# Two normalised transformer blocks on one core: how the mean square of the new x is formed, and in what shape each stage's first jobs run

## The chip, the cores and the metric

The kernel runs on one core of one Trainium2 chip. The metric is the device time of one execution in microseconds (us); the profiler's trace covers one execution. The activations are 256 tokens of 2048 features, the weights are fp32 in HBM, each read once.

## The reference, cut to what matters

```python
def rmsnorm(x, w):
    y = x * lax.rsqrt(jnp.mean(x * x, axis=-1, keepdims=True) + EPS)
    return y * w
# first block
h = rmsnorm(x, mix_pre_w) * (1 + sc_m) + sh_m
y = hybrid_mixer(h, ...)                     # ends in @ w_out
x = x + g_m * rmsnorm(y, mix_post_w)         # boundary 1
h = rmsnorm(x, ffn_pre_w) * (1 + sc_f) + sh_f
y = conv_ffn(h, ...)                         # w_up, causal conv, silu(g) * val, w_down
x = x + g_f * rmsnorm(y, ffn_post_w)         # boundary 2
# second block
h = rms_norm(x, norm1_w) * (1 + scale1) + shift1
proj = h @ w_in; ...; merged = sigmoid(g_a) * y_a + sigmoid(g_b) * y_b
x = x + gate1 * (merged @ w_o)               # boundary 3
h2 = rms_norm(x, norm2_w) * (1 + scale2) + shift2
x = x + gate2 * (jnp.square(jax.nn.relu(h2 @ w_ff1)) @ w_ff2)
# mod = silu(c) @ w_mod + b_mod gives sh, sc, g of a block (96 tiles of 128 features each)
```

## The kernel before, in words

Everything is held transposed: feature tiles of 128 partitions by T = 256 tokens. X has 16 such tiles; H is the stage's input, 16 tiles of 512 columns: 256 rounded to fp32r (the high part) and 256 of the rest (the low part).

A **job** makes one output tile: 16 (or 11, or 8) weight tiles of 128x128 along the features. The raw weights of a job come by one DMA into one of four `raw` buffers. They are cut into two **units** of 8 (6 and 5 for "down"). ScalarE rounds a unit into WH (L599), VectorE takes the rest into WL (L881); there are four units of space (NUNIT). TensorE does two matmuls per weight tile (L395, L396): WH against both parts of H, 512 columns, and WL against the high part, 256 columns, both into one PSUM bank of four (PM). When a job is done, ScalarE copies the second half of the bank out (`low_half`, L606) and VectorE adds the two halves (`take`, L907).

The program is a list of **slots**, one job each, that each engine walks in its own order: in slot s TensorE runs the job, ScalarE and VectorE make the units of the next one and finish the jobs of the slots before (`behind`, by a lag of 1 to 4). `STREAM` is the order of the loads on SP's queue: the jobs' weights, with **adaptive tiles** between them (`mod`, L889: VectorE multiplies a 128x2048 tile of w_mod or w_ada_2 with the activated c in `cb` and sums it). `spread` says how many of these go behind how many jobs. When the 96 tiles of the first block are done, GpSimd's queue loads c_2 into cb (L1338), and ScalarE applies Silu to it (L858) at the start of slot `AT_C2`, one behind the slot of the last of these tiles.

The stages are: small, conv and r (8 jobs) from H, "out" (16 jobs), then boundary 1; "up" and "down" in four groups, boundary 2; proj, aup, ga, gb with bup, "wo", boundary 3; ff1 and ff2. The first two jobs of a stage run side by side on TensorE, since each H tile is made as they go.

At boundaries 1 and 2 (`AT_NORM1`, `AT_NORM2`) this happens, with y ready in 16 tiles: the squares of y have been added up on VectorE (`add_square`, L932) into one tile, TensorE sums it over the partitions (`y_sum`, L409), ScalarE makes rstd by Ln and Exp (`to_rstd`, L609, L610, each with a table load). Then for 16 tiles GpSimd (even) and VectorE (odd) scale y and add it to X (L1308, L1313, L1260, L1267), ScalarE squares X (L615), and TensorE sums the squares (L404). A second Ln and Exp give X's rstd, and GpSimd or VectorE scale X by it (L1301, L1222), ScalarE rounds it to H (L621), VectorE takes the rest (L916). At boundary 3 the squares of X are already added up during "wo", so there is one Ln and Exp.

Of the kernel before, what the change touches and what calls it, by code (L numbers as in the profile page):

```python
# [40 lines left out]
CUT = {16: (8, 8), 11: (6, 5), 8: (8,)}  # L41


def jobs_of(kind, table, ids, nk=16, g=0):
    return [Job(kind, i, (table, g, i) if g >= 0 and table in ("w_down", "w_ff2_2") else (table, i), nk, g) for i in ids]
# [3 lines left out]
J_SMALL = [Job("small", i, ("w_in", i), 16) for i in SMALL_IDS]  # L49
J_CONV = [Job("conv", base + i, ("w_in", base + i), 16) for i in range(8) for base in (8, 16, 0)]  # L50
J_R = [Job("r", i, ("w_in", 40 + i), 16) for i in range(8)]
J_OUT = [Job("out", i, ("w_out", i), 16) for i in range(16)]


def up_group(g):
    return [Job("up", half + i, ("w_up", half + i), 16, g) for i in range(11 * g, 11 * g + 11) for half in (0, 44)]


def down_group(g):
# [3 lines left out]
J_FFN = (up_group(0) + up_group(1) + down_group(0) + up_group(2) + down_group(1) + up_group(3)  # L63
         + down_group(2) + down_group(3))
J_PROJ = [Job("proj", i, ("w_in_2", i), 16) for i in range(32)]
J_AUP = [Job("aup", i, ("w_a_up_2", i), 8) for i in range(16)]
J_GA = [Job("ga", i, ("w_in_2", 32 + i), 16) for i in range(16)]
J_GB = [j for i in range(16) for j in (Job("gb", i, ("w_in_2", 48 + i), 16), Job("bup", i, ("w_b_up_2", i), 8))]
J_WO = [Job("wo", i, ("w_o_2", i), 16) for i in range(16)]


def ff1_group(g):
    return [Job("ff1", i, ("w_ff1_2", i), 16, g) for i in range(16 * g, 16 * g + 16)]


def ff2_group(g):
# [3 lines left out]
J_FF2 = (ff1_group(0) + ff1_group(1) + ff2_group(0) + ff1_group(2) + ff2_group(1) + ff1_group(3)  # L80
         + ff2_group(2) + ff2_group(3))

JOBS = J_SMALL + J_CONV + J_R + J_OUT + J_FFN + J_PROJ + J_AUP + J_GA + J_GB + J_WO + J_FF2
INDEX = {id(j): n for n, j in enumerate(JOBS)}
UNITS_OF, UNIT_PARTS = [], []
for _n, _j in enumerate(JOBS):
    UNITS_OF.append([])
    _k = 0
    for _nk in CUT[_j.nk]:
        UNITS_OF[_n].append(len(UNIT_PARTS))  # L90
        UNIT_PARTS.append((_n, _k, _nk))
# [9 lines left out]
SLOTS = slots_of(J_SMALL + J_CONV + J_R, True) + [[]] * 3  # L101
SLOTS += slots_of(J_OUT, False) + [[]] * DRAIN
AT_NORM1 = len(SLOTS)
SLOTS += slots_of(J_FFN, True) + [[]] * DRAIN
AT_NORM2 = len(SLOTS)
SLOTS += slots_of(J_PROJ + J_AUP + J_GA, True)
AT_GB = len(SLOTS)
SLOTS += slots_of(J_GB, False) + [[]] * 2
SLOTS += slots_of(J_WO, False) + [[]] * DRAIN
AT_NORM3 = len(SLOTS)  # L110
SLOTS += slots_of(J_FF2, True) + [[]] * DRAIN
NSLOT = len(SLOTS)
SLOT_OF = {n: s for s, ns in enumerate(SLOTS) for n in ns}


UNIT_ENDS, JOB_ENDS = {}, {}
_at = 0
for _ns in SLOTS:
    for _which in range(len(CUT[JOBS[_ns[0]].nk]) if _ns else 0):
        for _n in _ns:  # L120
            _at += 1
            UNIT_ENDS[UNITS_OF[_n][_which]] = _at
            JOB_ENDS[_n] = _at


def spread(jobs, mods):
    out, at = [], 0
    for k, j in enumerate(jobs):
        out.append(("job", INDEX[id(j)]))
        while at < len(mods) and (at + 1) * len(jobs) <= (k + 1) * len(mods):  # L130
            out.append(("mod",) + mods[at])
            at += 1
    return out


def spread_behind(jobs, mods):
    return [("job", INDEX[id(jobs[0])])] + spread(jobs[1:], mods)
# [49 lines left out]
def build(nc, A, out):
    with ExitStack() as ctx:
# [20 lines left out]
        ones = sb("ones", [128, 128])  # L209
# [6 lines left out]
        lnb = sb("lnb", [128, T])  # L216
        sqa = sb("sqa", [128, T])
# [1211 lines left out]
```

## Time and profile before

| | us |
|---|---|
| median of 3 runs (2641.29 to 2645.98) | 2642.9 |
| the profiled execution, its own time | 2637.47 |
| its span in the trace | 2636.2 |
| TensorE busy | 2470.9 |
| VectorE busy | 2071.4 |
| ScalarE busy | 1283.6 |
| GpSimd busy | 125.0 |
| mean granted TensorE clock | 0.975 of full |

The span runs from the first to the last instruction, the own time has the launch with it. A row of the timeline gives start, length, engine, source line, operation, output and inputs by name, and in brackets how long the engine was idle before it and which instruction released it. Matmul lengths overlap; what a matmul costs is read from start to start.

### The profile page before, as it was taken

The numbers are of one execution on the slowest core, as the hardware profiler recorded it, in microseconds if no ns is written. First come the engines' busy times: TensorE is split into PE (matmuls) and PEld (weight loads), VectorE is DVE, ScalarE is ACT, GpSimd is POOL, SyncE is SP. The second block draws the span as 40 slices with busy tenths as digits, with TensorE's granted clock in tenths as the row PEclk, the third lists the DMA queues.
The fourth block names the chain that finished last, engine by engine and source line by source line (L and its number), as shares of the span: only waits on it lengthen the run. The fifth ranks groups of instructions, "written<-read, shape, count | busy, mean of one in ns | idle before, by whom it ended". The sixth has DMA issues, their size and how long they took to land.

```text
span 2636.2 us, 36120 instructions
## 1 busy us (share of the span) xinstructions
PE 2470.9 (94%) x13998; PEld 2145.6 (81%) x13998; DVE 2071.4 (79%) x2766; ACT 1283.6 (49%) x1898; POOL 125.0 (5%) x99
## 2 busy tenths in 40 slices
PE   1498999889989999999899999999999999999999
PEld 1387788778878888888688888888788888888888
DVE  7979998799978899899887746777688756656655
ACT  3354455564444444444645556655554444444443
POOL 2104300020000000000200000000010000000000
PEclk7699999999999999999999999999999999999999
DMA  9986678747767878778666754576668755555554
GB/s 382 354 309 231 247 305 332 296 160 270 267 230 272 297 259 322 279 253 316 221 263 238 272 193 176 192 256 255 224 226 302 270 183 188 190 192 192 187 183 142
DMA packets 97403, 654.05 MB, mean 248 GB/s; under 512 B 10816, under 2 KB 13248, under 8 KB 25936
## 3 DMA queue, kind: packets, MB, share of 16 engines
q1 hardware_dynamic: 96192, 647.54, 67.0%
q10 hardware_dynamic: 896, 3.15, 0.3%
q8 instruction: 111, 1.82, 0.3%
q0 software_dynamic: 144, 1.05, 0.1%
q14 instruction: 60, 0.49, 0.1%
HBM read 649.60 MB, written 2.10 MB: 247 GB/s over the span
## 4 chain that ended last, share of the span: by engine, by line
PE 83%; DVE 9%; issue 3%; ACT 2%; DMA 1%; POOL 1%; SPq 0%; ACTq 0%; DVEq 0%; POOLq 0%
PE PM L395 54%; PE PM L396 28%; DVE WL L881 2%; DVE raw L889 2%; DMA raw<-in_w_mod 1%; DVE H L916 1%; ACT WH L599 1%; POOL X L1313 0%; DVE QK L1107 0%; DVE tmps L1222 0%; DVE D L1113 0%; PE PS L490 0%; DMA cb<-in_c 0%; PE PS L501 0%; POOL Y L1308 0%
## 5 line engine op out<-in xcount | busy, mean ns | idle before, releaser
L395 PE MATMUL PM<-H,WH 128*128 128x512 f32 x4240 | 1502.5, 398 | 112.2 <-DVE WL L881 81.7
L599 ACT CAST WH<-raw 128x1024 fp32r<-128x1024 f32 (+1 forms) x882 | 886.2, 1012 | 996.0 <-PE PM L396 898.1
L881 DVE TENSOR_TENSOR WL<-raw,WH 128x1024 fp32r<-128x1024 f32 (+1 forms) x882 | 1029.9, 1186 | 426.5 <-ACT WH L599 425.5
L396 PE MATMUL PM<-H,WL 128*128 128x256 f32 x4240 | 1192.7, 281 | 0.0
L395 PEld LDWEIGHTS PM<-H,WH 128*128 128x128 f32 x4240 | 803.1, 189 | 303.4 <-DVE WL L881 57.8
L396 PEld LDWEIGHTS PM<-H,WL 128*128 128x128 f32 x4240 | 809.0, 191 | 0.6 <-issue 0.5
L889 DVE CUSTOM_DVE_ANT_0 raw<-raw,cb 128x2048 f32<-128x2048 f32 x192 | 447.1, 2336 | 16.5 <-DMA strict<-in_mats 14.1
L395 PE MATMUL PM<-FC,WH 128*128 128x512 f32 x1024 | 358.7, 393 | 0.0
L396 PE MATMUL PM<-FC,WL 128*128 128x256 f32 x1024 | 285.8, 279 | 0.0
L395 PE MATMUL PM<-FB,WH 128*128 128x512 f32 x704 | 246.9, 393 | 0.8 <-DVE WL L881 0.8
L395 PEld LDWEIGHTS PM<-FC,WH 128*128 128x128 f32 x1024 | 191.9, 187 | 45.8
L606 ACT COPY tmps<-PM 128x256 f32<-128x256 f32 x457 | 165.0, 362 | 79.4 <-PE PM L396 79.4
L396 PE MATMUL PM<-FB,WL 128*128 128x256 f32 x704 | 196.5, 279 | 0.0
L396 PEld LDWEIGHTS PM<-FC,WL 128*128 128x128 f32 x1024 | 191.9, 187 | 0.0
L395 PEld LDWEIGHTS PM<-FB,WH 128*128 128x128 f32 x704 | 131.9, 187 | 32.9 <-issue 1.4
L396 PEld LDWEIGHTS PM<-FB,WL 128*128 128x128 f32 x704 | 131.9, 187 | 0.0
L395 PE MATMUL PM<-YAB,WH 128*128 128x512 f32 x256 | 91.4, 396 | 0.6 <-DVE WL L881 0.6
L395 PE MATMUL PM<-Y,WH 128*128 128x512 f32 x256 | 89.7, 393 | 0.0
L395 PE MATMUL PM<-MG,WH 128*128 128x512 f32 x256 | 89.6, 393 | 0.0
L396 PE MATMUL PM<-YAB,WL 128*128 128x256 f32 x256 | 71.8, 280 | 0.0
L396 PE MATMUL PM<-Y,WL 128*128 128x256 f32 x256 | 71.4, 279 | 0.0
L396 PE MATMUL PM<-MG,WL 128*128 128x256 f32 x256 | 71.4, 279 | 0.0
(239 smaller groups left out, 1637.8 us busy)
## 6 DMA issues: line engine op xcount, KB each, us to landing
raw<-in_w_ff SPq DMA_DIRECT2D x128, 1024.0 KB, 4.8
raw<-in_w_in SPq DMA_DIRECT2D x113, 1024.0 KB, 5.1
raw<-in_w_mod SPq DMA_DIRECT2D x96, 1024.0 KB, 5.7
raw<-in_w_ada SPq DMA_DIRECT2D x96, 1024.0 KB, 5.1
raw<-in_w_up SPq DMA_DIRECT2D x88, 1024.0 KB, 5.1
raw<-in_w_down SPq DMA_DIRECT2D x64, 704.0 KB, 5.7
raw<-in_w_out SPq DMA_DIRECT2D x16, 1024.0 KB, 5.6
raw<-in_w_o SPq DMA_DIRECT2D x16, 1024.0 KB, 4.8
```

The lines of the kernel that those rows point to most:

```text
L395: PE.matmul(P[:, :], WH[:, us, k * 128:(k + 1) * 128], rhs, start=(kk == 0), stop=False)
L396: mm = PE.matmul(P[:, T:2 * T], WL[:, us, k * 128:(k + 1) * 128], rhs[:, 0:T], start=False, stop=(kk == j.nk - 1))
L599: S.copy(WH[:, u % NUNIT, 0:nk * 128], raw[:, i % NRAW, k0 * 128:(k0 + nk) * 128]).then_inc(s_hi, 1)
L606: S.copy(tmps[:, n % NBANK, :], bank(n)[:, T:2 * T]).then_inc(s_low, 1)
L881: V.tensor_tensor(WL[:, u % NUNIT, 0:nk * 128], raw[:, i % NRAW, k0 * 128:(k0 + nk) * 128], WH[:, u % NUNIT, 0:nk * 128].bitcast(F32), ALU ...
L889: V.tensor_tensor_reduce(w, w, cb[:, :], 1.0, 0.0, ALU.mult, ALU.add, mods[:, which, tile:tile + 1]).then_inc(s_mod, 1)
L916: V.scalar_tensor_tensor(out=H[:, i, T:2 * T], in0=t, scalar=eff[:, 16 + i:17 + i], in1=H[:, i, 0:T].bitcast(F32), op0=ALU.add, op1=ALU.su ...
```

## The change

- At boundaries 1 and 2 the mean square of the new x = x + z (z = g * rstd * y with weights) is put together from three sums: of y^2, of (g y)^2 and of x (g y), with S(x^2) of the old x kept in SX: S(x_new^2) = S(x^2) + 2 rstd S(x g y) + rstd^2 S((g y)^2). ScalarE and VectorE form the terms for each tile when the job that makes y is done, and add up 768 columns instead of 256. At the boundary TensorE sums over the partitions, VectorE does four steps of 256 columns (`mean_square`), ScalarE makes rstd2.
- X is then made tile by tile while H is made (`make_h`), on VectorE alone. GpSimd has no part between the stages.
- The first eight jobs after each boundary run side by side, weight tile by weight tile: a load brings two k-tiles for the eight jobs (rows of 256 columns from eight places), and the accumulators are the eight quarters of the two PS buffers, cleared by matmuls with zero weights (`clear`). Their outputs are worked off a few slots later (`openings`).
- These jobs, "out", "wo" and the last "down" group are FOLDED: high and low part are summed in the same 256 columns of PSUM, by three matmuls of 256 columns for each weight tile. They need no `low_half` and no `take`.
- The order of the jobs and of the adaptive tiles changes: FFN is 8 opening "up" jobs, then 36 "up", 16 "down" and so on; r has 10 adaptive tiles among 8 loads (6 before); 16 of the second block's go from FFN to later stages; AT_C2 is two slots later; the load of w_pool is on GpSimd's queue.
- ScalarE does the first tap of the FFN's convolution (VectorE before). Divisors of the means are in the matrix `mean` (1/2048) instead of in Ln's scale.

```diff
-STREAM += spread(J_SMALL[2:], _mm1[0:12]) + spread(J_CONV, _mm1[12:30]) + spread(J_R, _mm1[30:36])
-STREAM += spread(J_OUT[0:15], _mm1[36:48]) + spread(J_OUT[15:], [])
...
+STREAM += spread(L_SMALL[2:], _mm1[0:12]) + spread(L_CONV, _mm1[12:30]) + spread(L_R, _mm1[30:40])
+STREAM += spread(L_OUT[0:13], _mm1[40:48]) + spread(L_OUT[13:] + O_UP, [])
+STREAM += spread(L_FFN[0:40], mod_tiles(0, 80)) + spread(L_FFN[40:44], [])
...
-        AT_C2 = next(s for s in range(NSLOT) if (0, 95) in MODS_AT[s]) + 1
+        AT_C2 = next(s for s in range(NSLOT) if (0, 95) in MODS_AT[s]) + 3
...
+def opening_loads(table, jobs):
+    return [add_load((table, p), [[(INDEX[id(j)], k) for j in jobs] for k in (2 * p, 2 * p + 1)]) for p in range(8)]
...
+            def run_tile(n, kk, wh, wl):
+                j = JOBS[n]
+                rhs, ends = operand(j, kk), kk == j.nk - 1
+                if n in FOLDED:
+                    if n in OPENING:
+                        ends = ends and OPENING[n] % 2 == 1
+                    PE.matmul(acc(n), wh, rhs[:, 0:T], start=(kk == 0 and n not in OPENING), stop=False)
+                    PE.matmul(acc(n), wh, rhs[:, T:2 * T], start=False, stop=False)
+                    return PE.matmul(acc(n), wl, rhs[:, 0:T], start=False, stop=ends)
+                PE.matmul(bank(n)[:, :], wh, rhs, start=(kk == 0), stop=False)
+                return PE.matmul(bank(n)[:, T:2 * T], wl, rhs[:, 0:T], start=False, stop=ends)
...
+            def clear(half):
+                for c in range(2):
+                    PE.matmul(PS[half][:, c * 512:(c + 1) * 512], strict[:, 0:1].broadcast_to([128, 128]), cb[:, 0:512],
+                              start=True, stop=False)
...
+            def y_sums(use):
+                PE.wait_ge(s_yadd, 15 * (use + 1))
+                PE.matmul(S0, mean[:, :], ST[use][:, 0, :], start=True, stop=False)
+                PE.matmul(S23, mean[:, :], ST[use][:, 1:3, :].rearrange("p q t -> p (q t)"), start=True, stop=False)
+                PE.wait_ge(s_ysq, 16 * (use + 1))
+                PE.matmul(S0, mean[:, :], SQ[use][:, 1, 0, :], start=False, stop=True).then_inc(s_ysum, 1)
+                PE.wait_ge(s_yz, 16 * (use + 1))
+                PE.wait_ge(s_xz, 16 * (use + 1))
+                PE.matmul(S23, mean[:, :], SQ[use][:, 1, 1:3, :].rearrange("p q t -> p (q t)"), start=False,
+                          stop=True).then_inc(s_ysum, 1)
...
+                if s == AT_NORM1:
+                    PE.wait_ge(s_gact, 25)
+                    y_sums(0)
+                    clear(1)
+                    PE.wait_ge(s_u, 1)
+                    clear(0)
```

On ScalarE, `make_h` and what comes ahead of it at boundaries 1 and 2; on VectorE, `make_h` from its first three tiles on; GpSimd's end:

```diff
+            def make_h(use):
+                units = opening_of(use)
+                for i in range(16):
+                    S.wait_ge(s_td, 16 * use + i + 1)
+                    round_h(tmps[:, i % 4, :], i)
+                    if i + 2 < 16:
+                        round_unit(units[i + 2])
...
+                    S.wait_ge(s_ysum, 2 * use + 1)
+                    to_rstd(rstd, S0)
+                    load_ln()
+                    S.wait_ge(s_u, use + 1)
+                    to_rstd(rstd2, SX[:, :])
...
+                for i in range(3):
+                    gated(i)
+                    if i:
+                        new_x(i - 1, own[0] - 1)
+                new_x(2, own[0])
+                V.wait_ge(s_eff, (EFF_S1, EFF_S2, EFF_S3)[use])
+                V.wait_ge(s_rstd, (3, 5, 6)[use])
+                scaled(0)
+                scaled(1)
+                for i in range(16):
+                    if i:
+                        scaled(i + 1)
+                    V.wait_ge(s_hh, 16 * (use + 1) + i + 1)
+                    rest_h(tmps[:, i % 4, :], i)
+                    gated(i + 3)
+                    if i + 2 < 16:
+                        rest_unit(units[i + 2])
+                    new_x(i + 3, own[0])
...
-            add_y(0, lambda i: y_out[i])
-            h_tiles(1, lambda i: y_out[i])
...
+            G.wait_ge(s_h, 48)
+            G.dma_start(AT[:, 0:2048], A["w_pool_2"]).then_inc(s_wp, 16)
+            G.dma_start(invc, A["inv_count"].broadcast_to([128, 4, T])).then_inc(s_wp, 16)
```

How the instructions move, in the order in which an engine issues them. TensorE at boundary 1, before: the last "out" matmuls, the sum of y^2, sixteen sums of x^2, and the first "up" job (WH is 512 wide, WL 256).

```order
L395 MATMUL PM<-Y,WH 128x512
L396 MATMUL PM<-Y,WL 128x256
L409 MATMUL PS<-sqa,ones 128x256
L404 MATMUL PS<-tmps,ones 128x256 x16
L395 MATMUL PM<-H,WH 128x512
L396 MATMUL PM<-H,WL 128x256
```

The same place in the changed kernel (D and VN hold the terms of the three sums, cb with a zero column of strict clears the accumulators):

```order
L487 MATMUL PM<-Y,WH 128x256
L488 MATMUL PM<-Y,WH 128x256
L489 MATMUL PM<-Y,WL 128x256
L519 MATMUL PS<-D,mean 128x256
L520 MATMUL PS<-D,mean 128x512
L522 MATMUL PS<-VN,mean 128x256
L525 MATMUL PS<-VN,mean 128x512
L508 MATMUL PS<-cb,strict 128x512 x4
L487 MATMUL PS<-H,WH 128x256
L488 MATMUL PS<-H,WH 128x256
L489 MATMUL PS<-H,WL 128x256
```

The sixteen sums of x^2 are gone, two more sums of y and four clearing matmuls are there, and each weight tile has three matmuls.

VectorE at the same boundary in the changed kernel, from the four steps of `mean_square` to the second H tile (H is the rest of an H tile, QK is y, WL the rest of a unit):

```order
L1423 TENSOR_TENSOR SX<-SX,tmps 128x256
L1431 SCALAR_TENSOR_TENSOR QK<-QK,eff,rstd 128x256 x2
L1438 TENSOR_TENSOR X<-X,QK 128x256
L1431 SCALAR_TENSOR_TENSOR QK<-QK,eff,rstd 128x256
L1438 TENSOR_TENSOR X<-X,QK 128x256 x2
L1444 SCALAR_TENSOR_TENSOR tmps<-X,eff,rstd 128x256 x2
L1077 SCALAR_TENSOR_TENSOR H<-tmps,eff,H 128x256
L1431 SCALAR_TENSOR_TENSOR QK<-QK,eff,rstd 128x256
L1043 TENSOR_TENSOR WL<-raw,WH 128x1024
L1438 TENSOR_TENSOR X<-X,QK 128x256
L1444 SCALAR_TENSOR_TENSOR tmps<-X,eff,rstd 128x256
L1077 SCALAR_TENSOR_TENSOR H<-tmps,eff,H 128x256
```

Three X tiles are made before the first H tile; from then on VectorE issues five instructions for each H tile: scale, rest, gate, rest of a unit, add.

VectorE in the r stage of the changed kernel (L1050 is an adaptive tile, two rows each):

```order
L1043 TENSOR_TENSOR WL<-raw,WH 128x1024 x2
L1074 TENSOR_TENSOR Y<-QK,Y 128x256
L1146 SCALAR_TENSOR_TENSOR QK<-PF,cols,QK 128x256
L1068 TENSOR_TENSOR QK<-PM,tmps 128x256
L1050 ISA raw,mods<-raw,cb 128x2048
L1050 ISA mods 128x1
L1050 ISA raw,mods<-raw,cb 128x2048
L1050 ISA mods 128x1
```

A slot of the r stage had one adaptive tile or none; now it has one, and two slots of the stage have two.

## Rows read from the trace of the kernel before

**Rows 1.** The page, busy time, share of the span and instructions of each engine.

```profile
PE 2470.9 (94%) x13998; PEld 2145.6 (81%) x13998; DVE 2071.4 (79%) x2766; ACT 1283.6 (49%) x1898; POOL 125.0 (5%) x99
```

**Rows 2.** Timeline at boundary 1: start us, us, engine, line, operation [idle before].

```profile
517.56 0.28 PE L396 MATMUL PM<-Y,WL 128*128 128x256 f32 x1
...
539.08 0.47 ACT L609 ACTIVATE lnb<-PS,eps 128x256 f32<-128x256 f32 x1
...
540.87 0.42 ACT L610 ACTIVATE rstd<-lnb 128x256 f32<-128x256 f32 x1
541.38 1.04 DVE L1222 SCALAR_TENSOR_TENSOR tmps<-X,eff,rstd 128x256 f32<-128x256 f32 x1 [2.28 <-ACT rstd L610]
...
543.44 0.77 PE L395 MATMUL PM<-H,WH 128*128 128x512 f32 x1 [4.92 <-DVE H L916]
...
558.06 0.47 PE L395 MATMUL PM<-H,WH 128*128 128x512 f32 x1 [0.72 <-DVE WL L881]
```

**Rows 3.** Timeline of TensorE at boundaries 2 and 3.

```profile
1292.90 0.28 PE L396 MATMUL PM<-FB,WL 128*128 128x256 f32 x1
...
1319.61 0.77 PE L395 MATMUL PM<-H,WH 128*128 128x512 f32 x1 [4.92 <-DVE H L916]
...
1334.22 0.47 PE L395 MATMUL PM<-H,WH 128*128 128x512 f32 x1 [0.72 <-DVE WL L881]
...
1904.71 0.28 PE L396 MATMUL PM<-MG,WL 128*128 128x256 f32 x1
...
1916.51 0.77 PE L395 MATMUL PM<-H,WH 128*128 128x512 f32 x1 [8.41 <-DVE H L916]
...
1930.17 0.39 PE L395 MATMUL PM<-H,WH 128*128 128x512 f32 x1
```

**Rows 4.** Timeline where ScalarE waits for c_2 in the FFN stage.

```profile
764.49 0.08 DVE L889 DVE_READ_ACCUMULATOR2_ANT mods<- 128x1 f32 x1
...
768.80 0.28 PE L396 MATMUL PM<-H,WL 128*128 128x256 f32 x1
...
771.98 1.91 ACT L858 ACTIVATE cb<-cb 128x2048 f32<-128x2048 f32 x1 [12.58 <-DMA cb<-in_c]
...
776.22 0.77 PE L395 MATMUL PM<-H,WH 128*128 128x512 f32 x1 [7.15 <-DVE WL L881]
...
782.02 0.40 PE L395 MATMUL PM<-H,WH 128*128 128x512 f32 x1
```

**Rows 5.** Matmuls at full clock: timeline, one line's records, the chain.

```profile
2050.02 0.39 PE L395 MATMUL PM<-H,WH 128*128 128x512 f32 x1
...
2050.36 0.39 PE L395 MATMUL PM<-H,WH 128*128 128x512 f32 x1
...
L448 PEld LDWEIGHTS PS<-Q,K x16: 188/192/192, 214.6 to 216.3; 128*128 128x128 f32 x16
L448 PE MATMUL PS<-Q,K x16: 272/275/275, 214.7 to 216.4; 128*128 128x128 f32 x16
...
1429.99 3.43 PE PS L501 x8
```

**Rows 6.** Timeline of VectorE in the r stage.

```profile
420.49 2.28 DVE L889 CUSTOM_DVE_ANT_0 raw<-raw,cb 128x2048 f32<-128x2048 f32 x1
...
422.70 2.36 DVE L881 TENSOR_TENSOR WL<-raw,WH 128x1024 fp32r<-128x1024 f32 x2
424.97 0.42 DVE L913 TENSOR_TENSOR Y<-QK,Y 128x256 fp32r<-128x256 f32 x1
425.31 0.48 DVE L977 SCALAR_TENSOR_TENSOR QK<-PF,cols,QK 128x256 f32<-128x256 f32 x1
425.70 0.42 DVE L907 TENSOR_TENSOR QK<-PM,tmps 128x256 f32<-128x256 f32 x1
```

**Rows 7.** Busy us by stretch, PE, PEld, DVE, ACT, POOL; clock, DMA share, GB/s.

```profile
386.00:432.00 46.00, 46.00 (x267) 40.52 (x266) 40.67 (x55) 25.28 (x42) 0.00 (x0) 1.00 0.86 325
...
1906.00:1925.00 19.00, 9.16 (x37) 7.64 (x38) 13.86 (x23) 11.52 (x20) 8.21 (x8) 0.64 0.15 55
```

More of the change, by code:

```diff
@@ L59, in down_group @@
 def down_group(g):
     return [Job("down", i, ("w_down", g, i), 11, g) for i in range(16)]
[L63 to L66, printed above, removed]
+UP_OPEN = [Job("up", half + i, ("w_up", half + i), 16) for half in (0, 44) for i in range(4)]
+J_FFN = (up_pairs(range(4, 22)) + down_group(0) + up_pairs(range(22, 33)) + down_group(1)
+         + up_pairs(range(33, 44)) + down_group(2) + down_group(3))
@@ new lines, with add_load @@
+OPENING = {INDEX[id(j)]: o for js in (UP_OPEN, PROJ_OPEN, FF1_OPEN) for o, j in enumerate(js)}
+FOLDED = {n for n, j in enumerate(JOBS) if n in OPENING or j.kind in ("out", "wo") or (j.kind == "down" and j.g == 3)}
+BANK_OF, USE_OF = {}, {}
+_count = 0
+for _n in range(len(JOBS)):
+    if _n not in OPENING:
+        BANK_OF[_n], USE_OF[_n] = _count % NBANK, _count // NBANK
+        _count += 1
+CUT = {16: (8, 8), 11: (6, 5), 8: (8,)}
+LOADS, UNITS, UNITS_OF = [], [], []
+def add_load(src, units):
+    LOADS.append(src)
+    UNITS_OF.append(list(range(len(UNITS), len(UNITS) + len(units))))
+    UNITS.extend(units)
+    return len(LOADS) - 1
@@ new lines, in loads_of @@
+def loads_of(jobs):
+    out = []
+    for j in jobs:
+        n, k, units = INDEX[id(j)], 0, []
+        for nk in CUT[j.nk]:
+            units.append([(n, k + q) for q in range(nk)])
+            k += nk
+        out.append(add_load(j.src, units))
+    return out
+def opening_loads(table, jobs):
+    return [add_load((table, p), [[(INDEX[id(j)], k) for j in jobs] for k in (2 * p, 2 * p + 1)]) for p in range(8)]
+L_SMALL, L_CONV, L_R, L_OUT = (loads_of(js) for js in (J_SMALL, J_CONV, J_R, J_OUT))
@@ L126, in spread @@
-def spread(jobs, mods):
+            _u = UNITS_OF[_l][_which]
+            UNIT_ENDS[_u] = _at
+            for _n, _k in UNITS[_u]:
+                if _k == JOBS[_n].nk - 1:
+                    JOB_ENDS[_n] = _at
+                    if _n not in OPENING:
+                        DONE[-1].append(_n)
+def spread(loads, mods):
     out, at = [], 0
-    for k, j in enumerate(jobs):
-        out.append(("job", INDEX[id(j)]))
-        while at < len(mods) and (at + 1) * len(jobs) <= (k + 1) * len(mods):
+    for k, l in enumerate(loads):
+        out.append(("load", l))
+        while at < len(mods) and (at + 1) * len(loads) <= (k + 1) * len(mods):
@@ L234, in build @@
         with ExitStack() as ffn:
+            with ExitStack() as sums:
+                fb = sb("sums", [128, 9 * T], on=sums)
             FB = [sb(f"FB{i}", [128, 11, 2 * T], F32R, ffn) for i in range(2)]
@@ L326, in load @@
                     was = STREAM[i - NRAW]
-                    if was[0] == "job":
+                    if was[0] == "load":
                         SP.wait_ge(s_lo, UNITS_OF[was[1]][-1] + 1)
@@ L411, in gla, with x_sums @@
+            def x_sums():
+                PE.wait_ge(s_yadd, 45)
+                PE.matmul(S0, mean[:, :], gt[:, 2, :], start=True, stop=False)
+                PE.wait_ge(s_ysq, 48)
+                PE.matmul(S0, mean[:, :], gt[:, 1, :], start=False, stop=True).then_inc(s_ysum, 1)
             def gla(h):
@@ L475, in gla @@
                     for hd in range(4):
-                        mm = PE.matmul(PS[0][:, hd * T:(hd + 1) * T], ones[:, :], qv[:, hd, 0, :], start=True, stop=True)
+                        mm = PE.matmul(PS[0][:, hd * T:(hd + 1) * T], mean[:, :], qv[:, hd, 0, :], start=True, stop=True)
                     mm.then_inc(s_gpe, 1)
```

728 lines of the change are left out of this document (392 added, 336 removed).

## The prediction

> **What bounds the kernel now.** I read the page first, then the chain of waits, then the timeline where TensorE stands still. TensorE is busy for 94% of the span [rows 1], so a gain must come out of its idle stretches or its half-clock stretches. The long ones lie where one stage ends and the next begins.
> - First boundary [rows 2]: the last "out" matmul starts at 517.56, so a next one could start at 517.68 (the usual 0.12 later). The first "up" matmul starts at 543.44: 25.8 us. Its two side-by-side jobs (32 pairs of matmuls) last until 558.06. At 0.35 us a pair they need 11.2, so the boundary costs 558.06 - 517.68 - 11.2 = 29.2 us.
> - Second [rows 3]: 1334.22 - 1293.02 - 11.2 = 30.0 us. Third: 1930.17 - 1904.83 - 11.2 = 14.1 us.
> - A fourth stop is in the middle of the FFN stage [rows 4]: ScalarE stands 12.58 us for the new cb, no weights are cast, and TensorE waits from 768.92 to 776.22. The next nine pairs run at the lower of its two clock levels (0.64 us a pair) until 782.02. Loss: 7.3 + 5.8 - 9 x 0.35 = 9.95 us.
>
> Together 83.3 us. The rest of TensorE's idle time (its busy 94% leaves some 165 us) is not touched by the change.
>
> **Boundaries 1 and 2 after the change.** The sixteen-step walk over X (gate, add, square, sum) leaves the gap; what is left is a chain. From the end of the last matmul:
> 1. Sums. ScalarE squares y 0.5; TensorE's older sums (256 and 512 columns in fp32, 0.43 and 0.86 from [rows 5], where 512 columns take 3.43/4) run meanwhile, the closing one adds 0.43: 1.9 us.
> 2. First rstd: Ln, table load, Exp. From Ln's start at 539.08 to Exp's end at 541.29 it is 2.2 us [rows 2], and VectorE starts 0.1 after that; the Ln table now comes earlier, hidden under the last jobs.
> 3. Four dependent VectorE steps of 0.42 plus some 0.1 each for the hand-off: 2.1 us. The second Ln table load (1.28) lies under them.
> 4. Second rstd: 2.2 and the hand-off, 2.3 us.
> 5. Scale, round, rest of the first H tile. Before, from 541.38 to 543.44 it was 2.06, with the scale at 1.04 while GpSimd worked beside it (the same form takes 0.48 alone [rows 6]). Now about 1.6, and 0.2 for VectorE being late with its three new X tiles.
>
> Sum 10.3 us; at the second boundary VectorE's add of y comes ahead of the square: 10.5. TensorE's clearing matmuls (4 of 0.86, or 1.7 at the low clock) fit in: two before step 3 ends, two under step 4 and 5.
>
> Then the opening: per H tile TensorE has 8 jobs x 0.35 = 2.8 us of work. VectorE has, from start to start in [rows 6], three STT at 0.40 (scale, rest, gate), one WL at 1.13 (2.27 for two) and one add at 0.34: 2.68 us. So TensorE is just the slower one, where before a tile of two jobs (0.70) was the faster one. I give 2 us for ripple at each boundary: 0 if VectorE keeps up, 5 if its five instructions a tile pay that hand-off of 0.1 each (3.18 against 2.8, in the 13 tiles that have all five).
>
> The clock: before, the first pairs after a boundary ran at the low level, 1.2 GHz; the granted clock from 1906 to 1925 is 0.64 of the high one [rows 7]. Now TensorE has fp32 matmuls in most of the gap. Between nothing and 2.7 us (the low-level loss in rows 4) per boundary; I take 1.3, three times 4.
>
> **Boundary 3.** It had one rstd and still has: X 0.5, square 0.5, closing sum 0.5, rstd 2.2, then 1.6 to the first H, and the second clear (1.7 to 3.4) may end later than that: 6.0 us (5.5 to 7.3). VectorE has 0.40 + 0.40 + 1.13 per tile and is no limit.
>
> **The cb stop.** AT_C2 moves from +1 to +3: ScalarE comes to the wait two slots later. But the FFN order changed: it now has 36 "up" jobs and then "down" ones, so the 40th load and these slots are "down" slots of 11 x 0.35 = 3.85 us instead of 5.6. ScalarE comes 7.7 us later, where 12.58 were waited. VectorE's last adaptive tile, which frees cb, ends by my estimate 2.4 us sooner after its slot's start, its two WL being smaller and no tap ahead of it. So a wait of 12.58 - 7.7 - 2.4 = 2.5 us and the 1.9 us Silu stay. The four weight units cover that (before, those 14.5 us of ScalarE cost TensorE 7.3). I take 0.5 us left, at most 4.
>
> **Three matmuls instead of two.** 1072 weight tiles (256 out, 256 wo, 176 down, 384 opening) now take three of 256 columns instead of 512 + 256: same columns, one more start and weight load. A pair takes 0.35 us from start to start [rows 5], the 512 part 0.23, the 256 part 0.118 (the 0.12 of rows 3 and 5, averaged over a stage). Three times 0.118 is 0.354: +3.5 ns x 1072 = 3.8 us. That this holds needs the load hidden behind 256 columns; it is so for every WH load now, and the L448 row shows 16 matmul records of 128 columns, each with its own load, from 214.7 to 216.4: one every 0.113 us. So a load needs no more than 0.113, less than 0.118. The ends: 0 and, if each of three paid 10 ns more, 32 us. The trace has no run of three.
> The Trainium skill speaks against this part: "TensorE: Matmul & The Clock Gate", in The mechanism, says that a weight load overlaps running matmuls only when its row group differs, and under LDWEIGHTS prices it at columns / 1.2 = 107 ns. By that 1072 more loads are an estimated 115 us instead of 3.8. The same rule would make a pair of today 534 ns, and the rows show 350; the trace disagrees.
>
> **Adaptive tiles moved.** The 8 "r" loads now carry 10 instead of 6. A slot there takes VectorE 2.27 + 0.34 + 0.40 + 0.33 = 3.34 us, and an adaptive tile 2.21 more (420.49 to 422.70) [rows 6], so the stage is 8 x 3.34 + 10 x 2.21 = 48.8 us of VectorE against 45 of TensorE. DMA is as tight: 18 loads of 1 MB at 325/0.86 = 378 GB/s [rows 7] take 50 us. Some 3 us of slack cover it (in rows 4 VectorE was ready at 764.57, and TensorE ran dry at 768.92 with 1.23 for the unit). Taken 2 us, range 0 to 5. Later stages get 16 more such tiles out of the FFN, where VectorE now has slack from ScalarE's first tap; nothing.
> The opening loads have rows of 1 KB: 1 MB per 5.6 us is 187 GB/s, half of what [rows 7] shows; even at half speed they keep up. w_pool moves from SP's queue to GpSimd's, 10 us ahead of its reader: nothing.
>
> **Sum.** Left of the 83.3: 10.3 + 10.5 + 6.0 + 4 (ripple) + 4 (clock) + 0.5 + 3.8 + 2 = 41.1. Gain 42.2 us. The profiled execution took 2637.5 us (span 2636.2), so 2595.3; the median of the runs is 2642.9, 5.4 above it, so I say **2601 us**. A measurement of this kernel tells some 0.2% (5 us) from no change.
>
> **Rivals.**
> - A, openings bound by VectorE, and the r stage dry (chance 0.2). For: 2.68 against 2.8 is thin, and three engines hand each tile on in a fixed order. Against: the tile's scale is made one tile ahead, so nothing waits for what was just issued. Price: 3.3 us a tile, thus ripple 13 instead of 4, r stage 5 for 2, clock 8 for 4: 16 us more, 2617 us.
> - B, the chain's hand-offs are shorter and the clock stays up (0.12): gaps 9, no ripple, no clock loss, no folded cost: 15 us less, 2586 us.
> - C, third matmul start costs (0.06): each 256 at 0.128 instead of 0.118: 2633 us.
> - D, slower than before (0.03): weight loads are not fully hidden when three 256-column matmuls follow each other. It turns the sign when a tile costs over 42.2/1072 = 39 ns above 0.354, thus each matmul over 0.131 us. With the 0.19 that each load is recorded to last [rows 5] as the spacing, a tile is 0.57 and the time some 2830. Against: matmuls with a load each start 0.113 apart there. By the skill's figure above alone it would be an estimated 2601 + 111 = 2712.
> - E, the change does not do what it says (0.02): a hidden wait (s_ysum on late sums of the last slot, or the cb wait still whole) eats most of the gain: 2635 to 2643.
>
> **Numbers.** My forecast has 0.57. Its bounds: ripple 0 to 10, clock 0 to 8, r 0 to 5, cb 0 to 4, chain 2 either way. The range reaches over A and most of B: 2585 to 2622; C, D and E stay out. Faster 0.95 (mine, A, B, C), same 0.02, slower 0.03.
>
> **What would show it.** First "up" matmul 10 to 11 us after the last "out" one, "proj" the same, "ff1" 6; TensorE busy in every 2.8 us of the openings, with VectorE's WL as the last releaser if A is right; no stop above 1 us at the second Silu of cb; folded matmuls starting 0.117 to 0.118 apart (C: 0.128, D: above 0.131); at most short stops in the r stage. A gap above 13 us at a boundary, or 256-column matmuls at another spacing, would make the prediction wrong.

## The result

The changed kernel takes 2636.7 us (median of 12 runs, 2631.7 to 2639.4) against 2643.4 for the kernel before: a ratio of 0.9975 [0.9965, 0.9985]. That is 6.7 us faster, where 42 were forecast, and outside the range of 2585 to 2622. The page of the changed kernel, its first line on the engines:

```profile
PE 2491.8 (95%) x15044; PEld 2204.0 (84%) x15044; DVE 2036.8 (77%) x2689; ACT 1296.0 (49%) x1898; POOL 77.4 (3%) x45
```

TensorE is busy 21 us longer than in [rows 1], with 1046 more matmuls recorded. The timeline of TensorE at the three boundaries:

```profile
524.45 0.28 PE L489 MATMUL PM<-Y,WL 128*128 128x256 f32 x1
...
534.74 0.36 PE L487 MATMUL PS<-H,WH 128*128 128x256 f32 x1 [2.08 <-DVE H L1077]
...
1297.18 0.28 PE L489 MATMUL PM<-FB,WL 128*128 128x256 f32 x1
...
1302.47 1.19 PE L519 MATMUL PS<-sums,mean 128*128 128x256 f32 x2 [5.01 <-DVE sums L1101]
...
1314.51 0.36 PE L487 MATMUL PS<-H,WH 128*128 128x256 f32 x1 [2.08 <-DVE H L1077]
...
1904.77 0.29 PE L489 MATMUL PM<-MG,WL 128*128 128x256 f32 x1
...
1910.90 0.36 PE L487 MATMUL PS<-H,WH 128*128 128x256 f32 x1
```

From the place of a next matmul (0.12 behind the last) to the first of the opening: 10.2, 17.2 and 6.0 us, forecast 10.3, 10.5 and 6.0. The second one begins with 5.0 us in which VectorE was still at the sums of y. The openings last 47.5, 46.0 and 46.0 us. 384 matmuls at 0.120 are 46.1, so only the first lost anything (1.5 us).

The stop for c_2, against [rows 4]:

```profile
799.52 0.72 POOL L1543 DMA_DIRECT2D cb<-in_c  x1 [485.55 <-DVE mods L1050]
...
808.96 0.28 PE L491 MATMUL PM<-FB,WL 128*128 128x256 f32 x1
809.73 1.91 ACT L1020 ACTIVATE cb<-cb 128x2048 f32<-128x2048 f32 x1 [7.13 <-DMA cb<-in_c]
...
813.50 0.76 PE L490 MATMUL PM<-FB,WH 128*128 128x512 f32 x1 [4.27 <-DVE WL L1043]
...
819.33 0.39 PE L490 MATMUL PM<-FB,WH 128*128 128x512 f32 x1
```

The wait shrank from 12.58 to 7.13, but TensorE still stands for 4.4 us and then runs at the low clock until 819.33. The r stage:

```profile
429.40 1.99 ACT L722 CAST WH<-raw 128x1024 fp32r<-128x1024 f32 x2 [4.83 <-DMA raw<-in_w_out]
...
431.88 0.36 PE L487 MATMUL PM<-Y,WH 128*128 128x256 f32 x1 [1.61 <-issue]
```

ScalarE waits 4.8 us for w_out, and TensorE stands 1.8 us there and 1.4 us one unit later.

**Where the gain went.** Two things were in no term. First, the last down group took 70.1 us (1227.1 to 1297.2) where 176 tiles of 0.36 are 63.4. On its timeline the same row comes every 4.51 us:

```profile
1290.18 0.41 DVE L1197 TENSOR_TENSOR Y<-Y,PM 128x256 f32<-128x256 f32 x1
...
1290.63 0.42 ACT L757 ACTIVATE sums<-Y 128x256 f32<-128x256 f32 x1 [2.33 <-DVE Y L1197]
...
1290.95 0.49 ACT L758 ACTIVATE sums<-Y,eff 128x256 f32<-128x256 f32 x1
...
1291.35 1.44 ACT L722 CAST WH<-raw 128x768 fp32r<-128x768 f32 x2
...
1292.21 1.69 DVE L1043 TENSOR_TENSOR WL<-raw,WH 128x768 fp32r<-128x768 f32 x2 [1.09 <-ACT WH L722]
...
1293.82 0.95 DVE L1101 TENSOR_TENSOR sums<-sums 128x768 f32<-128x768 f32 x1
...
1294.69 0.42 DVE L1197 TENSOR_TENSOR Y<-Y,PM 128x256 f32<-128x256 f32 x1
```

It is a ring of two engines: ScalarE squares only when VectorE has added y, casts only behind the squares, and VectorE makes WL only from the cast and adds y only behind WL.

Second, nearly every pair of matmuls on H (a pair is what one weight tile takes: WH with 512 columns, then WL with 256) became slower, with no wait between them. Busy time in two stretches in the middle of "up" jobs (columns as in [rows 7]); before:

```profile
620.00:720.00 100.00, 100.00 (x579) 87.34 (x578) 92.95 (x143) 48.39 (x73) 0.00 (x0) 1.00 0.75 269
1060.00:1150.00 90.00, 90.00 (x521) 79.34 (x520) 84.84 (x127) 42.65 (x64) 0.00 (x0) 1.00 0.75 271
```

and after:

```profile
620.00:720.00 100.00, 100.00 (x567) 86.76 (x567) 90.03 (x133) 57.41 (x98) 0.00 (x0) 1.00 0.73 262
1060.00:1150.00 90.00, 90.00 (x511) 78.09 (x510) 72.93 (x106) 48.48 (x79) 0.00 (x0) 1.00 0.69 242
```

TensorE is 100% busy at full clock in all four, and does 2% fewer matmuls in the same time. From start to start a pair on H takes either 346.7 or 353.3 ns, for hundreds of pairs on end (352 pairs from 1040.96 in the changed kernel, all at 353.3), and one on FB or FC (the inputs of down and ff2) 350.0 before and 351.1 after. Over 2176 pairs on H in FFN and ff1, 1552 on FB and FC, and gb that is some 17 us.

### The profile page after: what moved, and what is told of

The parts are those of the page before. It is cut to its first block, busy times and chain, and to the rows that moved or that the text cites. A ratio compares the mean times of both kernels' runs of the same rounds, so it can differ in the third digit from the quotient of the medians.

```text
span 2636.5 us, 37987 instructions
## 1 busy us (share of the span) xinstructions
PE 2491.8 (95%) x15044; PEld 2204.0 (84%) x15044; DVE 2036.8 (77%) x2689; ACT 1296.0 (49%) x1898; POOL 77.4 (3%) x45
## 3 DMA queue, kind: packets, MB, share of 16 engines
q1 hardware_dynamic: 117536, 645.97, 68.8%
## 4 chain that ended last, share of the span: by engine, by line
PE 83%; DVE 10%; ACT 3%; issue 3%; DMA 1%; ACTq 0%; POOL 0%; DVEq 0%; POOLq 0%
PE PM L490 45%; PE PM L491 23%; DVE raw L1050 3%; DVE WL L1043 3%; PE PM L489 2%; PE PM L488 2%; PE PM L487 2%; PE PS L487 2%; PE PS L489 2%; PE PS L488 2%; ACT WH L722 1%; DMA X<-in_x 1%; DVE sums L1101 0%; DVE QK L1284 0%; DMA cb<-in_c 0%
## 5 line engine op out<-in xcount | busy, mean ns | idle before, releaser
L490 PE MATMUL PM<-H,WH 128*128 128x512 f32 x3856 | 1377.2, 401 | 87.4 <-DVE WL L1043 76.4
L491 PE MATMUL PM<-H,WL 128*128 128x256 f32 x3856 | 1086.3, 282 | 0.0
L490 PEld LDWEIGHTS PM<-H,WH 128*128 128x128 f32 x3856 | 729.6, 189 | 271.3 <-DVE WL L1043 58.5
L491 PEld LDWEIGHTS PM<-H,WL 128*128 128x128 f32 x3856 | 733.8, 190 | 0.6 <-issue 0.5
L1050 DVE CUSTOM_DVE_ANT_0 raw<-raw,cb 128x2048 f32<-128x2048 f32 x192 | 447.1, 2337 | 16.3 <-DMA strict<-in_mats 14.0
L490 PE MATMUL PM<-FB,WH 128*128 128x512 f32 x528 | 188.1, 398 | 4.3 <-DVE WL L1043 4.3
L491 PE MATMUL PM<-FB,WL 128*128 128x256 f32 x528 | 150.4, 285 | 0.0
L487 PE MATMUL PS<-H,WH 128*128 128x256 f32 x384 | 109.6, 286 | 4.2 <-DVE H L1077 4.2
L488 PE MATMUL PS<-H,WH 128*128 128x256 f32 x384 | 109.4, 285 | 0.0
L489 PE MATMUL PS<-H,WL 128*128 128x256 f32 x384 | 109.3, 285 | 0.0
L487 PEld LDWEIGHTS PS<-H,WH 128*128 128x128 f32 x384 | 74.4, 194 | 6.4 <-issue 6.4
L487 PE MATMUL PM<-Y,WH 128*128 128x256 f32 x256 | 72.2, 282 | 2.8 <-issue 1.6
```

The lines of the kernel that those rows point to most:

```text
L487: PE.matmul(acc(n), wh, rhs[:, 0:T], start=(kk == 0 and n not in OPENING), stop=False)
L488: PE.matmul(acc(n), wh, rhs[:, T:2 * T], start=False, stop=False)
L489: return PE.matmul(acc(n), wl, rhs[:, 0:T], start=False, stop=ends)
L490: PE.matmul(bank(n)[:, :], wh, rhs, start=(kk == 0), stop=False)
L491: return PE.matmul(bank(n)[:, T:2 * T], wl, rhs[:, 0:T], start=False, stop=ends)
L1050: V.tensor_tensor_reduce(w, w, cb[:, :], 1.0, 0.0, ALU.mult, ALU.add, mods[:, which, tile:tile + 1]).then_inc(s_mod, 1)
```

## The experiments

Each time stands beside that of the kernel before on the same chip, as a ratio. The changed kernel's is 0.9975.

**The same kernels again.** No edit.

> The kernel before, unchanged, for a second trace. In the first trace a pair of matmuls on H took either 346.7 or 353.3 ns, without anything between, and changed from one to the other only at a stop of TensorE; it was 346.7 in all of the FFN after the opening and in all of ff1, 353.3 in most of the proj stage. Theory CHANCE (the level is drawn anew at a stop and kept until the next): in a second execution the FFN's or ff1's level may differ from the first, and the time moves by 8.5 us for the FFN and by 6 us for ff1. Theory FOLDING (three matmuls of 256 columns ahead of a stage leave it at the slow level): no such tiles here, so FFN and ff1 are at 346.7 again.

> The changed kernel, unchanged, for a second trace. In its first one FFN, the first proj jobs and ff1 were all at 353.3 ns a pair. FOLDING: all three stages begin at 353.3 again. CHANCE: each has an even chance of either level, so all three slow again only once in eight, and a stage that comes out fast makes the time 6 to 8.5 us shorter.

Before, a second time: 2644.8 us, and another picture. 606 up pairs from 559 and 479 ff1 pairs from 1935 were at 353.3, where the first trace had 346.7:

```profile
620.00:720.00 100.00, 100.00 (x568) 86.77 (x568) 91.19 (x137) 47.14 (x71) 0.00 (x0) 1.00 0.72 262
1060.00:1150.00 90.00, 90.00 (x521) 79.38 (x520) 82.52 (x125) 43.33 (x64) 0.00 (x0) 1.00 0.75 277
```

1085 pairs of 6.7 ns are 7.2 us, and this execution took 7.3 more than the profiled one. So there are two levels, and the execution that I had read had drawn the fast one in both places. After, a second time (2638.2): the same levels as in the first, slow at up, proj and ff1, and slow again behind each down and ff2 group. Chance alone doesn't make that likely. The stop for c_2 was shorter here: ScalarE waited 5.98 us, and the down group around it took 66.4 us, where the first trace has 7.13 and 68.8. Behind FB and FC the kernel before came back to 346.7 in both traces, the changed one to 353.3.

**The ring.** VectorE at the last down group:

```diff
                 side(s, 0)
+                early = [n for n in (DONE[s - 1] if s else []) if JOBS[n].kind == "down" and JOBS[n].g == 3]
+                for n in early:
+                    behind(n, 1)
                 for l in SPLITS[s]:
```

> In the last down group VectorE adds y and makes x times y ahead of the rests of the next weights, instead of behind them. Theory RING: there ScalarE casts, VectorE makes two rests, adds up, adds y, and ScalarE squares before it can cast again: 0.83 + 1.6 + 0.87 + 0.45 + 0.72 = 4.5 us a job against TensorE's 11 x 0.36 = 3.96. Without the ring a job takes 3.96, the group 63.5 us instead of 70, and the gap at boundary 2 shrinks from 17.2 to some 11 us since VectorE is no longer behind: 12 to 14 us less. Theory LOAD (VectorE has simply too much work there, 4.2 us a job of its own): the group stays near 70 us and the time within 2 us of the change.

2627.0 us, 0.9937 [0.9924, 0.995]: 10 us less than the change, where 12 to 14 were expected. The same place in its timeline:

```profile
1278.99 0.42 DVE L1197 TENSOR_TENSOR Y<-Y,PM 128x256 f32<-128x256 f32 x1 [0.50 <-PE PM L489]
...
1282.91 0.42 DVE L1197 TENSOR_TENSOR Y<-Y,PM 128x256 f32<-128x256 f32 x1 [0.50 <-PE PM L489]
```

3.92 us a job, and VectorE now waits for TensorE. The group takes 63.5 us and the gap 14.2 (1290.42 to 1304.65), against 17.3 (both from the last matmul's start). RING holds. The gap is 3 us longer than expected:

```profile
1292.77 1.19 PE L519 MATMUL PS<-sums,mean 128*128 128x256 f32 x2 [2.07 <-DVE sums L1101]
1293.75 1.92 PE L520 MATMUL PS<-sums,mean 128*128 128x512 f32 x2
1295.46 0.91 PE L522 MATMUL PS<-sums,mean 128*128 128x256 f32 x2
```

TensorE's first sums wait for VectorE's last adding up, then run at the low clock level (granted clock 0.50 from 1292.8 to 1296; 0.98 and 1.71 us from start to start, 0.43 and 0.86 at boundary 1), and the closing one, on which rstd hangs, comes behind them.

**c_2.** `AT_C2` at +5 instead of +3.

> AT_C2 at +5 instead of +3, nothing else. The changed kernel waits 7.13 us for c_2, TensorE stands 4.4 us and then runs at the low clock until 819.3; the 176 jobs' pairs around it take 68.9 us against 61.8 in the next such group. Theory LATE (two slots of 3.9 us cover the wait of 7.1): TensorE does not stop there, 7 us less. Theory LOAD: the four weight units cannot cover even the 1.9 us of the Silu, and 3 us or more of stop stay: at most 4 us less.

2631.4 us, 0.9953 [0.994, 0.9967]: 5.4 to 6 us less, of the 7 that LATE had. TensorE has no gap over 0.45 us between 780 and 860, and the group takes 61.7 us. LATE holds; the 7 came from a trace with a long wait.

**The place in SBUF.** In the compiled programs Y, FB and FC start at byte 153056 of a partition before the change and at 153088 after it. A tile takes a multiple of 32 bytes, and the new one of a single column (`unused`, the operand of the early Ln table load) stands ahead of them.

```diff
-        eps = sb("eps", [128, 1])
-        unused = sb("unused", [128, 1])
+        eps2 = sb("eps", [128, 2])
+        eps, unused = eps2[:, 0:1], eps2[:, 1:2]
```

> The changed kernel, with the one new column `unused` put beside eps in one tile of two columns. Nothing else: but Y, FB, YAB, MG and FC, which lie behind them in SBUF, then start 32 bytes past a multiple of 64 (153056), as in the kernel before, and not on one (153088), as in the changed kernel; H is at a multiple of 64 in both. Theory ADDRESS: that place sets the matmuls' spacing. Pairs on FB and FC go from 351.1 to 350.0 ns, and those on H that follow them from 353.3 to 346.7; the jobs straight behind an opening stay at 353.3. 704 + 512 pairs of 6.7 ns and some 1800 of 1.1 ns, with gb: 10 to 12 us less than the change. Theory CHANCE: no difference but what is drawn, within 3 us. Theory FOLDING: pairs behind an opening set all, FB 351.1 and H 353.3 stay, within 2 us.

2628.5 us, 0.9948 [0.9935, 0.9961]: 7 to 8 us less, for a column. FB and FC pairs at 350.0, H behind them at 346.7, H behind an opening at 353.3, as ADDRESS said; it had put the gain at 10 to 12 us. Some of that went to out, whose tiles of three matmuls took 360.0 ns here and 356.0 in the changed kernel (1.0 us):

```profile
620.00:720.00 100.00, 100.00 (x569) 86.67 (x567) 89.98 (x136) 57.11 (x96) 0.00 (x0) 1.00 0.74 262
1060.00:1150.00 90.00, 90.00 (x521) 79.36 (x520) 74.95 (x108) 50.27 (x82) 0.00 (x0) 1.00 0.70 247
```

The kernel before with a dead `unused` behind its eps:

> The kernel before with one more column of 4 bytes behind eps, which nothing uses, so that Y, FB, YAB, MG and FC start at a multiple of 64 bytes. ADDRESS: FB and FC pairs go from 350.0 to 351.1 ns, H pairs behind them from 346.7 to 353.3: 704 + 512 pairs of 6.7 ns, and the rest, 10 us slower than before. FOLDING and CHANCE: as before, within 2 us.

2655.4 us, 1.0044 [1.0031, 1.0057]: 11 us slower by a tile that nothing uses. In its trace FB and FC pairs are at 351.1 and H behind them at 353.3:

```profile
620.00:720.00 100.00, 100.00 (x579) 88.15 (x578) 92.94 (x142) 48.26 (x72) 0.00 (x0) 1.00 0.75 269
1060.00:1150.00 90.00, 90.00 (x511) 77.99 (x511) 81.14 (x121) 42.09 (x64) 0.00 (x0) 1.00 0.73 271
```

Then a dead tile of 32 bytes ahead of H (`pad = sb("pad", [128, 8])`):

> The changed kernel with a dead tile of 32 bytes ahead of H, so that H, the raw weights, WH, WL and all tiles behind them start 32 bytes past a multiple of 64. ADDRESS: H too then has one level, 350.0 a pair, in place of 353.3: all 2176 H pairs of FFN and ff1 gain 3.3 ns (7 us), FB and FC 1.1 ns (2 us): some 10 us less than the change. Had the place of WH or WL a part in it, pairs would come out at some other spacing. CHANCE and FOLDING: within 2 us of the change.

2636.1 us, 0.9973: as the change, with its levels. So it isn't the address as such, but how two tiles lie to one another. With `unused` beside eps and the dead tile ahead of WH instead:

> The column beside eps, and a dead tile of 32 bytes between raw and WH: now WH and WL start 32 bytes past a multiple of 64, and everything that is multiplied with them (H, Y, FB, YAB, MG, FC) on one. So far FB and FC were fast when they lay 32 bytes off from WH and from H, and not when all of them were alike, on either half. Theory WEIGHTS (what counts is the moving tile against WH): H too is now off from WH, so its pairs are at one level, 350.0 or 346.7, also behind an opening, FB and FC at 350.0: 2620 to 2626 us. Theory TILES (what counts is FB, FC against H): FB and FC are like H again, pairs at 351.1 and 353.3 as in the change: 2637.

2633.7 us (2621.6 to 2637.9, the widest spread here), 0.9961, and neither theory. FB and FC pairs are at 350.0, so what counts for them is the moving tile against the weights: 350.0 in each kernel where they lie 32 bytes apart modulo 64, 351.1 in each where they don't. The openings' matmuls, on H, went from 120.0 to 118.3 ns. But H's pairs kept two levels: 346.7 behind FB, 353.3 behind FC.

**The third matmul.** out, wo and the last down group with two (512 and 256 columns); what the low columns gather is left out of y.

```diff
+                if n in FOLDED and n not in OPENING:
+                    PE.matmul(bank(n)[:, :], wh, rhs, start=(kk == 0), stop=False)
+                    return PE.matmul(bank(n)[:, T:2 * T], wl, rhs[:, 0:T], start=False, stop=ends)
                 if n in FOLDED:
```

> out, wo and the last down group with two matmuls a weight tile (512 and 256 columns) as before, and not three; what the 256 low columns gather is left out of y, everything else is as in the change. The prediction took 3.5 ns a tile for the third matmul; the trace shows a tile at 356 ns in out, 360 in wo, 360 in the openings, against 350. Theory START (each matmul costs its columns and some 13 ns, so a third is 10 ns more a tile): 688 tiles of 6 to 10 ns, out 1.5 us shorter, wo 2.5 us shorter, the last down group no shorter since the ring sets it: 4 us less. Theory HIDDEN (the third costs the 3.5 ns of the prediction): 1.7 us less, within the spread.

2633.2 us, 0.9966 [0.9955, 0.9978], against 0.9975 [0.9965, 0.9985] of the change: the times don't tell it. The traces do: a wo tile takes 351.1 ns with two and 360.0 with three (120 a matmul in rows such as these of the changed kernel), an out tile 351.1 and 356:

```profile
1812.73 0.28 PE L487 MATMUL PM<-MG,WH 128*128 128x256 f32 x1
1812.85 0.28 PE L488 MATMUL PM<-MG,WH 128*128 128x256 f32 x1
1812.97 0.28 PE L489 MATMUL PM<-MG,WL 128*128 128x256 f32 x1
1813.09 0.28 PE L487 MATMUL PM<-MG,WH 128*128 128x256 f32 x1
```

**The r stage.** `spread(L_R, _mm1[30:36])` and `spread(L_OUT[0:13], _mm1[36:48])`.

> The changed kernel with six adaptive tiles among the r loads and twelve among out, as before, and not ten and eight. In the change the r stage and the first out jobs lose some 3 us to late weights. Theory DRY (the four more tiles are the cause): the stops of 1.8 and 1.4 us go, 3 us less. Theory ELSEWHERE (they only move): the out stage, which has its 5.7 us a job filled on VectorE by the three sums, loses as much: within 1 us of the change.

2634.3 us, 0.997 [0.9959, 0.9982]. The two stops are gone from the trace (no gap over 0.6 us from 330 to 524); the time can't tell 1 us from 3. out ran at 120.0 ns a matmul here instead of 118.7, so its end came 0.8 us sooner and not 3. DRY had the cause of the stops, ELSEWHERE the time.

**What keeps H slow behind an opening.** TensorE waits there until ScalarE has copied the outputs:

```diff
+                if s == AT_NORM1 + 8:
+                    PE.wait_ge(s_o, 2)
+                elif s == AT_NORM2 + 8:
+                    PE.wait_ge(s_o, 4)
+                elif s == AT_NORM3 + 8:
+                    PE.wait_ge(s_gh, 1)
```

> With the column beside eps, and TensorE waits behind each opening until ScalarE has copied the outputs (1 to 3 us each). In seven traces with openings the jobs straight behind one were at 353.3 ns a pair, at up and ff1 each time. Theory FOLDING (the run of three-matmul tiles leaves the slow level if nothing stops TensorE): after a stop the level is drawn anew, so some of the three stages come out at 346.7; each that does gets back 3.8 (up) or 2.6 us (ff1). Theory PLACE (these jobs are slow by where they stand or by their data): all three stay at 353.3.

2641.8 us in one run, with stops of 3.2, 3.2 and 4.4 us. Up and proj stayed at 353.3, ff1 came out at 346.7, for the first time in a kernel with openings. PLACE falls, by this one draw in one execution. The stops cost more than they can bring.

**Three edits at once**, ring, c_2 and place.

> Three edits at once: y added ahead of the rests in the last down group, AT_C2 at +5, and the new column beside eps. Alone they gave 9.8, 5.4 and 8.2 us against the change's 2636.7. Theory ADDITIVE (they act at different places): 2613 us, 1.2% below the kernel before. Theory OVERLAP (a later wait, or the level of the pairs, takes some of it back): 2618 or more.

2612.1 us, 0.9889 [0.9876, 0.9902], beside a before of 2641.5: additive, and by its ratio the fastest kernel here that computes everything. On it, one extra matmul ahead of the first ordinary job behind each opening (and the same with 256 columns):

```diff
+                        if t == 0 and which == 0 and l in (L_FFN[0], L_PROJ[0], L_FF2[0]):
+                            PE.matmul(bank(n)[:, 0:128], WH[:, u % NUNIT, c], H[:, 15, 0:128], start=True, stop=True)
```

> The combined kernel (2612.1) with one extra matmul of 128 columns at the start of the first ordinary job behind each opening; the job's first matmul overwrites what it writes. In ten traces the pairs behind an opening were at 353.3 ns at up and at ff1 each time, 20 of 20, where the stream never stopped; behind a stop one of two was at 346.7. Theory STATE (the level is a state that the run of three matmuls leaves, and one odd matmul can shift it): up and ff1 come out at 346.7, 6.4 us less, 2606. Theory START (only a stop of TensorE draws it anew): 353.3 stays, 2612.

> The same with 256 columns in the extra matmul. STATE: if it is a matter of order (a wide one behind an even number of narrow ones), this also changes the level, or changes it where 128 does not; 2606 if so. START: 2612, as with 128.

2611.4 and 2613.4 us, 353.3 behind each opening in both: STATE falls in the form that I gave it, one odd matmul changes nothing. Last, the openings without their middle matmul (WH against H's low part is left out):

```diff
-                    PE.matmul(acc(n), wh, rhs[:, T:2 * T], start=False, stop=False)
+                    if n not in OPENING:
+                        PE.matmul(acc(n), wh, rhs[:, T:2 * T], start=False, stop=False)
```

> The combined kernel without the middle matmul of each weight tile in the openings (WH against the low part of H, which is left out of their outputs); out, wo and the last down group as they are. TensorE then has 8 x 0.24 = 1.9 us a tile of work and waits for VectorE, so this shows two things: what VectorE's five instructions need for a tile (prediction: 2.68 us by their sum, up to 3.18 with hand-offs), and the level behind an opening with stops in it. FOLDING: with stops the level behind is drawn, some of the three at 346.7. PLACE: 353.3 at all three.

2585.2 us. VectorE is the limit of the first opening now, and its tile can be read:

```profile
552.84 0.41 DVE L1439 TENSOR_TENSOR X<-X,PF 128x256 f32<-128x256 f32 x1
...
555.50 0.41 DVE L1439 TENSOR_TENSOR X<-X,PF 128x256 f32<-128x256 f32 x1
```

2.66 us, with no hand-offs. Up, proj and ff1 are at 353.3 here too, so three matmuls a tile aren't needed for that, and FOLDING in its narrow sense falls: what goes ahead in all 13 is matmuls of 256 columns alone. In the 13 traces with openings and no stop behind them, up and ff1 began slow 26 times of 26; in the three of the kernel before and its shifted form, 3 times of 6.

## Why the prediction was wrong

The terms of the sum, as the trace of the changed kernel has them:

| term | forecast us | in the trace |
|---|---|---|
| chain, boundary 1, 2, 3 | 10.3, 10.5, 6.0 | 10.2, 17.2, 6.0 |
| ripple and clock | 8 | 1.5 |
| the stop for c_2 | 0.5 | 7.1 |
| third matmul, 1072 tiles | 3.8 | 9.7 |
| r stage | 2 | 3.2 |
| last down group | no term | 6.7 |
| level of the pairs | no term | some 17 |

(7.1: the down group with the stop took 68.8 us, the next one 61.7. 9.7: openings, wo and down 816 tiles of 10 ns, out 256 of 6.) The losses come to 79 us of the 83.3, where the two profiled executions differ by nothing (2637.5 and 2637.9); some 5 us are not placed. Against the medians the change gains 6.7. A likely reason is that those of before hold slow draws too; one more trace shows such a draw, and how many of the other runs had one is not shown.

- **The chain held at boundaries 1 and 3**: 10.2 us for 10.3, with rstd's Ln at 1.9 us as forecast, and 6.0 for 6.0. **At boundary 2 its first step failed.** The prediction let TensorE's older sums run while ScalarE squares, and took 10.5 in all. They waited 5.0 us for VectorE's last adding up and then ran at the low clock: the gap was 17.2, past the 13 that the prediction had named as a sign of being wrong. Without the ring it was still 14.1, with rstd's Ln 5.9 us behind the last matmul instead of 2.1. So 3.1 us of the excess are VectorE's lateness out of the ring, and 3.6 the sums: their wait and the low clock. In combined, where the first of them ran at the high level (0.50 and 0.86 us), the gap was 12.4.
- **The step that failed next is one that isn't there.** The prediction walked the queues at the boundaries and in the openings, and costed the folded down group by its matmuls alone. The edit takes ScalarE's `low_half` and VectorE's `take` away there and puts a round trip in: ScalarE's squares behind VectorE's add, in the same slot as the casts. Ring and gap cost 10 us (ring_cut).
- **The cb stop.** Forecast 2.5 us of wait left; it was 7.13. Its time is counted here from the start of the last adaptive tile's last row (the read-out, 799.13, and 764.49 in [rows 4]). ScalarE came 3.5 us after that, where it came 5.1 before it in [rows 4]: a shift of 8.6 against the 10.1 worked out. And from there to the Silu it took 10.6 us, where [rows 4] have 7.5; I had held that time fixed. The four units didn't cover what was left. It cost 7.1, above the end of 4 that I had kept. That is one draw of how long the load takes: in the second trace the stop cost 4.8, and c2_later gives 5.4 to 6 back.
- **The third matmul.** I took three times the 0.118 of a WL matmul. That row is what the narrow one takes next to a wide one; the wide one took 0.230, so a pair's two starts (0.3467 in all) cost 0.0267 over its 768 columns at 2.4 GHz, 0.0133 each, and three of them 0.320 + 0.040 = 0.360. The openings and wo measured just that, and the last down group too once the ring was cut (63.5 us for 176 tiles). But the sum is made behind the result: from a pair of 0.3533 it would be 0.370, and out's tiles took 0.356. So that each start costs is shown, a fixed price of one isn't. By the rule and the figure of the Trainium skill that the prediction weighed ("TensorE: Matmul & The Clock Gate", The mechanism and LDWEIGHTS) a tile would be at an estimated 0.64 (three times 107 for the load and 107 for the columns); the trace disagrees.
- **The level of the pairs** could be seen in the trace of before (its proj stage had 353.3 beside the 346.7 of FFN), and I read 0.35 as one number. One thing that moves it, a 32-byte step in SBUF, stands in the diff as one line. Place alone is worth 7 to 8 us in the changed kernel and 11 in the old one. Another part of the 17 is not place: the 960 pairs straight behind the openings of up and ff1 at 353.3 are 6.4 us.
- **Ripple and clock** were taken too high, 8 for 1.5. VectorE's 2.68 us for a tile was right (2.66), and TensorE's tile of eight jobs was 2.88 and not 2.80, so the margin was 0.2.
- **Rivals.** A's mechanism didn't come in the openings; its other half, the r stage, did in part. C had the right kind (each start costs) at the wrong size, 0.120 for 0.128. E's time (2635 to 2643) is the one that came, and both waits that it names were there in part: the late sums at boundary 2 (6.7 us more than forecast) and the c_2 wait (6.6 more). Together they are some 13 of the 36 us, so the number is more luck than mechanism. At 0.02 that was far too little for "some wait that I haven't looked for".

What stays open: which state H's pairs are in behind an opening and why, and why it has two levels with the weights on either side. That the slow one follows an opening of narrow matmuls is what 26 of 26 show, not how. With place and this apart, the level still differs between executions.

## What to carry to other kernels

Where an edit takes an eviction away, walk the slot of both engines that finish the job again: a wait in each direction within one slot is a ring, and its length is the sum of both engines' work, not the larger. Print where every operand of a matmul lies before and after an edit that adds a tile, however small, and compare matmuls per 100 us in stretches that the edit doesn't touch. A single trace is one draw: what it shows of a level has to be seen in a second one before 0.3% is built on it.

## What the hardware showed that I had not expected

- The spacing of back-to-back fp32r pairs (512 and 256 columns, full clock, TensorE never idle) has discrete values: 346.7 or 353.3 ns on H, kept over hundreds of pairs and changed at a stop or at a change of the moving tile. It differs between executions of one kernel: the two seen of the kernel before took 2637.5 and 2644.8 us.
- A moving tile (FB, FC) 32 bytes off the weights modulo 64: 350.0 ns a pair; in line with them: 351.1, and H behind it at 353.3 instead of 346.7 when H is itself in line with the weights.
- A third matmul of 256 columns, with its own weight load, costs little over its columns: 360 ns a tile against 346.7 to 353.3 for two. out's tiles took 356.0 in the changed kernel and 360.0 with `unused` beside eps.
- The 1 MB broadcast load of c_2 took 10.2 us from GpSimd's issue to the Silu that waited for it, between down jobs; in eight more traces of that order 8.5 to 10.5, and 7.1 and 7.4 in the kernel before, between up jobs.
